# Key transfers ahead of the bias additions, split nine to seven, and one step of the recurrence half a half-tile later

## The chip, the core and the metric

The kernel runs on one core of one Trainium2 chip. The metric is the device time of one execution, in microseconds. The engines are named as in the profile: PE (TensorE, the matrix products), PEld (its weight loads), DVE (VectorE), ACT (ScalarE), POOL (GpSimd) and SP (SyncE, which here only issues transfers).

## The reference

A decoder trunk of two layers on 512 positions of width 1024, in float32. Layer 0 is a gated linear recurrence (HGRN2) with 16 heads of 128 x 128 state, in chunks; layer 1 is dilated windowed attention with a relative-position bias. Both have one in-projection, a gate and one out-projection. Of the recurrence, per head and chunk:

```
b = cumsum(log_f);  b_last = b[-1]
q_dec  = q * exp(b)
scores = causal(q_dec @ (k * exp(-b)).T)
o      = scores @ v + q_dec @ state
state  = exp(b_last) * state + (k * exp(b_last - b)).T @ v
o      = o * rsqrt(mean(o * o) + EPS)
```

The bias of the attention is a table row per bucket of distance, added to the logits of the second layer: `bias = bias_table[bucket]`.

## The kernel before, in words

Every engine has a program of its own, written out by hand in order, and semaphores join them. The 16 heads of a layer are done in four quads of four heads. The first three quads are a loop on each engine (so one body serves all three); the fourth is written out.

PE does the projections in float32 as three products each (high x high, low x high, high x low; line 566). A head of the first layer has three tiles of weights: forget gate, query, gate. A tile is 24 products on one of three banks `proj`, done in two halves of twelve. Between the halves of head h, `hg_body` puts a step of the recurrence of head h - 1 (`recurrence`): behind half 0 the scores (L779), behind half 2 the updates `keys.T @ v` (L803), behind half 3 the outputs (L814 and L817), behind half 4 the norm sum (L824 and L825). Halves 2 and 3 are the query tile.

The updates need the keys with positions and features exchanged. In the first three quads DVE turns blocks of 32 x 32 within the partitions (L1573, L1576), and 16 transfers of 12 KB, called strips here, put them where they belong (L307): eight issued by POOL and eight by SP, in `move_strips`. PE waits for both sums of arrivals (`keys_low`, `keys_high`) before L803. From the updates DVE makes the three states (L1548 to L1551), which the outputs read. DVE's program goes on behind them with the next head: its forget gate (L1558), the running sum (L1566), a split of weights into high and low (L1390), and then the low half of the square of the previous head's output (L1615, `osq_lo`), which the norm sum reads. ACT's program has, for the same stretch: the logarithm of the forget gate (L1190), two exponentials of the running sum (L1194, L1198), then the square (L1154) and its high half (L1156).

POOL also builds the table of the bias: 55 additions on rows of 16 partitions (L476), half of them ahead of the first quarter of transposed values (`turn_chunks(None)`), half behind, then the loop over the quads, then the stores of the table (L494 to L505), the first load of a head's bias (L453) and the transfers of the second layer's values (L529). SP loads all weights, in order, four tiles ahead, and issues its strips between two loads.

Of the kernel before, what the change touches and what calls it, by code (L numbers as in the profile page):

```python
# [32 lines left out]
ALU = mybir.AluOpType  # L33
# [8 lines left out]
KT = D // P  # L42
# [4 lines left out]
CH = 32  # L47
NC = P // CH
GROUPS = 3
# [9 lines left out]
EXT = 384  # L59
# [50 lines left out]
HG = Layer(0, 0, 0, 3, 1)  # L110
# [22 lines left out]
def program(nc, x, ln_g, hg_w_in, hg_lb, hg_norm, hg_w_out, at_w_in, at_w_out, rel_bias, final_g,  # L133
            consts, classes, relmask, out):
    ctx = ExitStack()
    with ctx:
        def sb(name, shape, dt=F32):
            return ctx.enter_context(nc.sbuf_tensor(name, shape, dt))
# [39 lines left out]
        turned_keys = turned_row[:, 0:(ST - 1) * P].rearrange("p (q b n) -> p q b n", q=NC, n=CH)  # L178
# [5 lines left out]
        kT = sb("kT", [P, ST - 1, P])  # L184
# [37 lines left out]
        ext_sb = qk[:, 0:4, :].rearrange("p a b -> p (a b)")[0:H, 0:GROUPS * EXT]  # L222
# [5 lines left out]
        relb_sb = bias_n[0:H, 0:GROUPS * BUCKETS]  # L228
# [15 lines left out]
        def sems(names):  # L244
            return [sem(n) for n in names.split()]
# [6 lines left out]
        ext_ready, ext_stored, bias_stored = sems("ext_ready ext_stored bias_stored")  # L252
# [18 lines left out]
        keys_turned, keys_low, keys_high = sems("keys_turned keys_low keys_high")  # L271
# [22 lines left out]
        def head(q, h):  # L294
            return q * HQ + h

        def by_transfer(last):
            return not last
# [1 line left out]
        def square_of(transfer):  # L300
            return tmp[:, 0, :] if transfer else enb[:, :]

        def move_strips(eng, to, moved):

            for c in to:
                for i in range(NC):
                    eng.dma_start(kT[c * CH:(c + 1) * CH, :, i * CH:(i + 1) * CH],  # L307
                                  turned_keys[i * CH:(i + 1) * CH, c, :, :]).then_inc(moved, 16)

        def own_keys(g):  # L310
            return g - (H - HQ) + 1

        def quads(eng, body):

            with eng.Fori(0, NQ - 1) as q:
                body(q, False)
            body(NQ - 1, True)

        def wait_turn(eng, met, signal, value):


            eng.wait_ge(signal, value)
            eng.sem_inc(met, 1)

        def wait_emptied(eng, layer, q, e):

            _, bank, before = layer.event(q, e)
            eng.wait_ge(bank_free[bank], before + 1)
# [43 lines left out]
        def _(sp):  # L372
# [13 lines left out]
            def load_after(layer, q, n, last):  # L386

                number, slot, _ = layer.tile(q, n)
                ahead = n + SLOTS
                if q is None:  # L390
                    where = (None, "value", ahead // 4, ahead % 4) if ahead < layer.pro else \
                        (0, *layer.kind(ahead - layer.pro, False))
                elif ahead < layer.quad_tiles(last):
                    what = layer.kind(ahead, last)
                    where = (q + 1 if what[0] == "value" else q, *what)
                elif not last:
                    where = (q + 1, *layer.kind(ahead - layer.T, False))
                elif layer is HG:
                    where, layer = (None, "value", 0, ahead - layer.quad_tiles(last)), AT
                else:  # L400
                    return
                wait_turn(sp, sp_met, w_ready, number + 1)
                load(slot, *tile_source(layer, 0 if where[0] is None else where[0], *where[1:], where[0] is not None))
# [19 lines left out]
            for layer in (HG, AT):  # L423
                for n in range(layer.pro):
                    load_after(layer, None, n, False)

                def body(q, last):
                    for n in range(layer.quad_tiles(last)):
                        load_after(layer, q, n, last)
                        h = (n - SLOTS) // HG.per_head  # L430
                        if layer is HG and n - SLOTS == h * HG.per_head and 0 <= h < HQ and by_transfer(last):
                            wait_turn(sp, sp_met, keys_turned, head(q, h) + 1)
                            move_strips(sp, range(NC // 2, NC), keys_high)
                quads(sp, body)

            sp.wait_ge(O_done, 2 * H)
# [12 lines left out]
        def _(pool):  # L449
# [11 lines left out]
            def turn_chunks(q):  # L461

                for s in (1, 3):
                    _, bank, filled = HG.event(q, s + (0 if q is None else HG.heads))
                    wait_turn(pool, pool_met, bank_free[bank], filled + 1)
                    for c in range(NC):
                        pool.dma_start(v_sb[0][c * CH:(c + 1) * CH, s, :],
                                       staged_hg[(NC - 1 - c) * CH:(NC - c) * CH, s // 2, :]).then_inc(v_turned[s // 2], 16)

            runs = list(bias_runs())  # L470
            for n, (g, bucket, first, count) in enumerate(runs):

                if n == len(runs) // 2:
                    turn_chunks(None)
                run = slice(g * EXT + first, g * EXT + first + count)
                ins = nc.gpsimd.tensor_scalar(ext_sb[:, run], ext_sb[:, run],  # L476
                                              relb_sb[:, bucket * GROUPS + g:bucket * GROUPS + g + 1], None, ALU.add)
            ins.then_inc(ext_ready, 1)

            def move_keys(q, h):  # L480

                wait_turn(pool, pool_met, keys_turned, head(q, h) + 1)
                move_strips(pool, range(NC // 2), keys_low)

            def hg_body(q, last):
                for h in range(HQ):
# [3 lines left out]
                    turn_chunks(q)  # L490
            quads(pool, hg_body)

            pool.wait_ge(ext_ready, 1)
            pool.dma_start(ext_dram.rearrange("g h e -> h g e"),  # L494
                           ext_sb.rearrange("h (g e) -> h g e", g=GROUPS)).then_inc(ext_stored, 16)
# [65 lines left out]
        def _(pe):  # L561
# [5 lines left out]
                                           start=(first and n == 0), stop=(last and n == 2))  # L567
                return ins

            def head_tile(layer, q, n, half, first=False):  # L570

                number, slot, _ = layer.tile(q, n)
                _, bank, before = layer.event(q, n)
                if half == 0:
                    pe.wait_ge(w_ready, number + 1)
                    pe.wait_ge(bank_free[bank], before)
                for k in range(half * KT // 2, (half + 1) * KT // 2):
                    if first:
                        pe.wait_ge(u_ready, k + 1)
                    ins = split_matmuls(proj[bank], lambda a: w[a][:, slot, k * P:(k + 1) * P],  # L580
                                        lambda b: u[b][:, k, :], k == 0, k == KT - 1)
                if half:
                    ins.then_inc(proj_done, 1)

# [207 lines left out]
            def updates(g, h, transfer):  # L792

                if h == 0:
                    for turned in v_turned:
                        pe.wait_ge(turned, (g // HQ + 1) * 16 * NC)
                if transfer:
                    pe.wait_ge(keys_low, 8 * NC * NC * (g + 1))
                    pe.wait_ge(keys_high, 8 * NC * NC * (g + 1))
                else:  # L800
                    pe.wait_ge(kT_ready, own_keys(g))
                for b in range(ST - 1):
                    ins = nc.tensor.matmul(p_U[:, b * P:(b + 1) * P], keys_of(b), v_sb[0][:, b, h * P:(h + 1) * P],  # L803
                                           start=True, stop=True)
                ins.then_inc(U_done, 1)
# [33 lines left out]
            def hg_body(q, last):  # L839
                for h in range(HQ):  # L840
                    for half in range(2 * HG.per_head):
                        head_tile(HG, q, HG.per_head * h + half // 2, half % 2, first=(h == 0 and half < 2))
                        if h:
                            recurrence(head(q, h - 1), h - 1, half, by_transfer(last))
                for half in range(KT):
                    if last:
                        out_column(HG, q, HG.heads + half // 2, HG.heads + half, half, range(HQ - 1))
                    else:
                        values(HG, q, 0, half // 2, half % 2)
                    recurrence(head(q, HQ - 1), HQ - 1, half, by_transfer(last))  # L850
                out_projection(HG, q, last)
            quads(pe, hg_body)

            for k in range(KT):
# [1090 lines left out]
def bias_runs():  # L1945

    for g in range(GROUPS):
        seen = [e for e in range(EXT) if distance(g, e) is not None]
        for bucket, run in itertools.groupby(seen, lambda e: int(bucket_of(np.array(distance(g, e))))):
            run = list(run)  # L1950
            assert run == list(range(run[0], run[-1] + 1))
            yield g, bucket, run[0], len(run)
# [36 lines left out]
```

## Time and profile before

| | |
|---|---|
| median of 3 runs | 1585.5 us (1585.32 to 1586.35) |
| the profiled execution | 1585.65 us |
| its span, first to last instruction | 1583.9 us |
| busy: PE, PEld, DVE, ACT, POOL | 1575.3, 1304.4, 813.3, 628.4, 417.2 us |
| granted clock of PE | 1.000 |

The profile is one execution. A row of its timeline gives the start and the duration of an instruction (or of a run of alike ones), and in brackets how long the engine was idle ahead of it and what ended that. A wait row gives the engine that waited, the engine or transfer that it waited for, the sum, the number of times and the longest. Durations of products are modelled and overlap; the distance between two starts is what a product costs.

### The profile page before, as it was taken

How to read it: one execution, taken by the hardware profiler on the slowest of the kernel's cores; microseconds unless marked ns; L12 is line 12 of the kernel's file. 1: busy time of each engine (PE TensorE's matmuls, PEld its weight loads, DVE VectorE, ACT ScalarE, POOL GpSimd, SP SyncE). 2: the span in 40 equal slices, each digit the busy share in tenths (PEclk: the TensorE clock that was granted, in tenths of full speed). 3: DMA queues.
4: the chain of work that ended last, by engine and by line, in shares of the span. 5: the costliest groups of instructions: out<-in, count | busy, mean ns of one | idle time of the engine just before them, and what ended most of it. 6: DMA issues, size and time to landing. Idle time of an engine off the chain costs nothing.

```text
span 1583.9 us, 23925 instructions
## 1 busy us (share of the span) xinstructions
PE 1575.3 (99%) x8611; PEld 1304.4 (82%) x8611; DVE 813.3 (51%) x1439; ACT 628.4 (40%) x1066; POOL 417.2 (26%) x790
## 2 busy tenths in 40 slices
PE   9999999999999999999999999999999999999998
PEld 8788888888887888888888888888888888888887
DVE  7784685586577733444333444433345441434445
ACT  6453453454354533333232333332343332233333
POOL 5621122122100092222173211248022225502210
PEclk9999999999999999999999999999999999999999
DMA  6334323333621354444344443435344433534421
GB/s 194 108 90 123 84 89 111 84 89 113 185 80 46 123 145 105 105 104 116 87 144 110 117 96 94 104 95 164 91 104 109 115 84 127 146 90 110 109 73 67
DMA packets 281990, 171.63 MB, mean 108 GB/s; under 512 B 72320, under 2 KB 254672, under 8 KB 281904
## 3 DMA queue, kind: packets, MB, share of 16 engines
q1 hardware_dynamic: 215200, 139.93, 31.6%
q0 software_dynamic: 24560, 29.42, 6.3%
q10 hardware_dynamic: 42144, 1.05, 1.5%
q8 instruction: 63, 1.03, 0.3%
q14 instruction: 23, 0.19, 0.0%
HBM read 144.37 MB, written 5.71 MB: 95 GB/s over the span
## 4 chain that ended last, share of the span: by engine, by line
PE 95%; DVE 1%; POOL 1%; ACT 1%; issue 0%; DMA 0%; ACTq 0%; POOLq 0%
PE proj L566 82%; PE inner L566 3%; PE inner L947 2%; PE inner L942 2%; PE inner L900 1%; PE inner L881 1%; PE inner L814 1%; POOL qk L476 1%; PE inner L817 1%; PE inner L803 1%; PE inner L779 1%; PE inner L896 0%; POOL kT L307 0%; PE inner L824 0%; PE inner L825 0%
## 5 line engine op out<-in xcount | busy, mean ns | idle before, releaser
L1390 DVE TENSOR_TENSOR w_lo<-raw,w_hi 128x1024 fp32r<-128x1024 f32 x252 | 307.4, 1221 | 465.7 <-ACT w_hi L994 462.6
L566 PE MATMUL proj<-u_hi,w_hi 128*128 128x512 f32 x1280 | 505.9, 395 | 0.0
L566 PE MATMUL proj<-u_lo,w_hi 128*128 128x512 f32 x1280 | 499.0, 390 | 0.0
L566 PE MATMUL proj<-u_hi,w_lo 128*128 128x512 f32 x1280 | 498.8, 390 | 0.0
L994 ACT ACTIVATE w_hi<-raw 128x1024 fp32r<-128x1024 f32 x252 | 265.3, 1054 | 190.0 <-PE proj L566 128.9
L566 PEld LDWEIGHTS proj<-u_hi,w_hi 128*128 128x128 f32 x1280 | 240.4, 188 | 53.4 <-issue 4.0
L566 PEld LDWEIGHTS proj<-u_hi,w_lo 128*128 128x128 f32 x1280 | 240.3, 188 | 51.5
L566 PEld LDWEIGHTS proj<-u_lo,w_hi 128*128 128x128 f32 x1280 | 240.5, 188 | 48.1
L540 POOL DMA_DIRECT2D rows<-qx x240 | 118.0, 500 | 254.6 <-DVE qx L1818 252.7
L566 PE MATMUL proj<-w_hi,u_hi 128*128 128x512 f32 x440 | 173.7, 395 | 0.0
L566 PE MATMUL proj<-w_hi,u_lo 128*128 128x512 f32 x440 | 171.4, 390 | 0.0
L566 PE MATMUL proj<-w_lo,u_hi 128*128 128x512 f32 x440 | 171.4, 390 | 0.0
L1328 ACT ACTIVATE qk<-proj 128x512 f32<-128x512 f32 x96 | 57.1, 594 | 238.6 <-PE proj L566 238.6
L520 POOL DMA_DIRECT2D v<-qk x192 | 103.3, 541 | 54.9 <-PE inner L947 54.2
L1254 ACT ACTIVATE rows<-rows,negm 128x160 f32<-128x160 f32 (+2 forms) x128 | 56.7, 444 | 140.3 <-DVE negm L1778 140.3
L307 POOL DMA_DIRECT2D kT<-rows x96 | 52.2, 552 | 214.7 <-DVE rows L1576 214.7
L453 POOL DMA_DIRECT2D bias_n<-bias_tiles x16 | 9.3, 578 | 341.3 <-DVE rows L1768 330.2
L566 PE MATMUL proj<-y_hi,w_hi 128*128 128x512 f32 x248 | 97.0, 391 | 0.7 <-DVE sg L1527 0.4
L566 PEld LDWEIGHTS proj<-w_hi,u_hi 128*128 128x128 f32 x440 | 82.6, 188 | 17.9 <-DVE w_lo L1390 0.9
L566 PEld LDWEIGHTS proj<-w_hi,u_lo 128*128 128x128 f32 x440 | 82.6, 188 | 17.5
L566 PE MATMUL proj<-y_hi,w_lo 128*128 128x512 f32 x248 | 96.6, 389 | 0.0
L566 PE MATMUL proj<-y_lo,w_hi 128*128 128x512 f32 x248 | 96.5, 389 | 0.0
(220 smaller groups left out, 1729.7 us busy)
## 6 DMA issues: line engine op xcount, KB each, us to landing
raw<-at_w_in SPq DMA_DIRECT2D x160, 512.0 KB, 4.3
raw<-hg_w_in SPq DMA_DIRECT2D x63, 512.0 KB, 4.1
rows<-qx POOLq DMA_DIRECT2D x240, 44.0 KB, 2.5
raw<-hg_w_out SPq DMA_DIRECT2D x16, 512.0 KB, 3.6
raw<-at_w_out SPq DMA_DIRECT2D x16, 512.0 KB, 4.8
v<-rows POOLq DMA_DIRECT2D x64, 64.0 KB, 2.3
v<-qk POOLq DMA_DIRECT2D x192, 16.0 KB, 3.2
v<-x SPq DMA_DIRECT2D x4, 512.0 KB, 6.1
```

The lines of the kernel that those rows point to most:

```text
L307: eng.dma_start(kT[c * CH:(c + 1) * CH, :, i * CH:(i + 1) * CH], turned_keys[i * CH:(i + 1) * CH, c, :, :]).then_inc(moved, 16)
L476: ins = nc.gpsimd.tensor_scalar(ext_sb[:, run], ext_sb[:, run], relb_sb[:, bucket * GROUPS + g:bucket * GROUPS + g + 1], None, ALU.add)
L520: pool.dma_start(v_sb[2][own:own + STEPS, r, :], staged(q, 2, s)[c * RES + r::CLASSES * RES, :]).then_inc(v_moved[s], 16)
L540: pool.dma_start(pT_far[j * CH:(j + 1) * CH, i, :, :], turned[i * CH:(i + 1) * CH, j, :, :])\
L566: ins = nc.tensor.matmul(bank[:, :], stationary(a), moving(b), start=(first and n == 0), stop=(last and n == 2))
L779: ins = nc.tensor.matmul(to, aft[:, b * P + c * CH:b * P + (c + 1) * CH], q_steps(b, 0, c, NC - c), start=True, stop=True)
L942: nc.tensor.matmul(p_O[:, c * P:(c + n) * P].rearrange("p (t i n) -> p t i n", t=n, n=CH), v_sb[0][:, c, h * P:(h + 1) * P], tiles(2 * c, ...
L947: ins = nc.tensor.matmul(by_class[:, r], v_sb[c][:, r, h * P:(h + 1) * P], tiles(i, 1)[:, 0], start=False, stop=(i == len(TILES) - 1), ski ...
L994: nc.scalar.activation(w["hi"][:, slot, :], raw[:, slot, :], ACT.Copy).then_inc(hi_ready, 1)
L1254: nc.scalar.activation(probs[:, i, 0:n], probs[:, i, 0:n], ACT.Exp, bias=negm[:, i:i + 1], accum_out=stat[:, i // ST, 1, b:b + 1]).then_in ...
L1328: nc.scalar.activation(o, src, ACT.Copy, scale=QSCALE if i in (Q0, Q1, Q2) else 1.0)\
L1390: nc.vector.tensor_tensor(w["lo"][:, slot, :], raw[:, slot, :], w["hi"][:, slot, :].bitcast(F32), ALU.subtract).then_inc(w_ready, 1)
```

## The change

Three edits. The second half of the bias additions is moved behind the loop over the quads. POOL issues nine of a head's 16 strips and SP seven. In the first three quads the updates of a quad's first head no longer stand between half 2 and half 3 of the second head but six products later, within half 3; the other heads' updates stay.

```diff
+        STRIPS = [(c, i) for c in range(NC) for i in range(NC)]
+        BY_POOL = 9
-        def move_strips(eng, to, moved):
+        def move_strips(eng, strips, moved):
 
-            for c in to:
-                for i in range(NC):
-                    eng.dma_start(kT[c * CH:(c + 1) * CH, :, i * CH:(i + 1) * CH],
-                                  turned_keys[i * CH:(i + 1) * CH, c, :, :]).then_inc(moved, 16)
+            for c, i in strips:
+                eng.dma_start(kT[c * CH:(c + 1) * CH, :, i * CH:(i + 1) * CH],
+                              turned_keys[i * CH:(i + 1) * CH, c, :, :]).then_inc(moved, 16)
...
-                            move_strips(sp, range(NC // 2, NC), keys_high)
+                            move_strips(sp, STRIPS[BY_POOL:], keys_high)
...
             runs = list(bias_runs())
-            for n, (g, bucket, first, count) in enumerate(runs):
-
-                if n == len(runs) // 2:
-                    turn_chunks(None)
-                run = slice(g * EXT + first, g * EXT + first + count)
-                ins = nc.gpsimd.tensor_scalar(ext_sb[:, run], ext_sb[:, run],
-                                              relb_sb[:, bucket * GROUPS + g:bucket * GROUPS + g + 1], None, ALU.add)
-            ins.then_inc(ext_ready, 1)
+            def add_bias(some):
+
+                for g, bucket, first, count in some:
+                    run = slice(g * EXT + first, g * EXT + first + count)
+                    ins = nc.gpsimd.tensor_scalar(ext_sb[:, run], ext_sb[:, run],
+                                                  relb_sb[:, bucket * GROUPS + g:bucket * GROUPS + g + 1], None, ALU.add)
+                return ins
+
+            add_bias(runs[:len(runs) // 2])
+            turn_chunks(None)
...
-                move_strips(pool, range(NC // 2), keys_low)
+                move_strips(pool, STRIPS[:BY_POOL], keys_low)
...
             quads(pool, hg_body)
 
+            add_bias(runs[len(runs) // 2:]).then_inc(ext_ready, 1)
...
-            def head_tile(layer, q, n, half, first=False):
+            def head_tile(layer, q, n, half, first=False, between=None):
...
+                    if between and k == half * KT // 2 + KT // 4 - 1:
+                        between()
...
-                    pe.wait_ge(keys_low, 8 * NC * NC * (g + 1))
-                    pe.wait_ge(keys_high, 8 * NC * NC * (g + 1))
+                    pe.wait_ge(keys_low, 16 * BY_POOL * (g + 1))
+                    pe.wait_ge(keys_high, 16 * (len(STRIPS) - BY_POOL) * (g + 1))
...
-                        head_tile(HG, q, HG.per_head * h + half // 2, half % 2, first=(h == 0 and half < 2))
-                        if h:
+                        shifted = h == 1 and by_transfer(last)
+                        head_tile(HG, q, HG.per_head * h + half // 2, half % 2, first=(h == 0 and half < 2),
+                                  between=(lambda: updates(head(q, 0), 0, True)) if shifted and half == 3 else None)
+                        if h and not (shifted and half == 2):
                             recurrence(head(q, h - 1), h - 1, half, by_transfer(last))
```

The order on POOL, before: the end of the additions and the start of the loop. `qk` is where the bias rows stand for now, `kT<-rows` are the strips.

```order
L476 TENSOR_SCALAR qk<-qk,bias_n 16x3
L476 TENSOR_SCALAR qk<-qk,bias_n 16x2 x2
L476 TENSOR_SCALAR qk<-qk,bias_n 16x1 x5
L315 UNCONDITIONAL_BRANCH
L315 ISA
L307 DMA kT<-rows 32x3x32 x8
```

After the change the loop follows the transposed values (`v<-qk`) at once, and its line numbers are one higher:

```order
L476 TENSOR_SCALAR qk<-qk,bias_n 16x21
L476 TENSOR_SCALAR qk<-qk,bias_n 16x16
L468 DMA v<-qk 32x512 x8
L316 UNCONDITIONAL_BRANCH
L316 ISA
L308 DMA kT<-rows 32x3x32 x9
```

The 28 additions that stood ahead of the branch now stand behind the loop, ahead of the store of the bias rows, and a head's strips on POOL are nine.

The order on PE, before, at the updates of a quad's first head, in the second head's query tile (bank `proj2`; `inner2` takes the updates): six of the twelve products of half 3 are shown behind L803.

```order
L566 MATMUL proj2<-u_hi,w_hi 128x512
L566 MATMUL proj2<-u_lo,w_hi 128x512
L566 MATMUL proj2<-u_hi,w_lo 128x512
L796 ISA
L798 REGISTER_ALU
L803 MATMUL inner2<-v0,kT 128x128 x3
L566 MATMUL proj2<-u_hi,w_hi 128x512
L566 MATMUL proj2<-u_lo,w_hi 128x512
L566 MATMUL proj2<-u_hi,w_lo 128x512
L566 MATMUL proj2<-u_hi,w_hi 128x512
L566 MATMUL proj2<-u_lo,w_hi 128x512
L566 MATMUL proj2<-u_hi,w_lo 128x512
```

And after the change, where L566, L803, L814 and L817 have become L570, L809, L820 and L823:

```order
L804 REGISTER_ALU
L805 REGISTER_ALU
L809 MATMUL inner2<-v0,kT 128x128 x3
L570 MATMUL proj2<-u_hi,w_hi 128x512
L570 MATMUL proj2<-u_lo,w_hi 128x512
L570 MATMUL proj2<-u_hi,w_lo 128x512
L570 MATMUL proj2<-u_hi,w_hi 128x512
L570 MATMUL proj2<-u_lo,w_hi 128x512
L570 MATMUL proj2<-u_hi,w_lo 128x512
L820 MATMUL inner3<-rows,v0 128x128 x2
L823 MATMUL inner3<-qx,state 128x128
L820 MATMUL inner3<-rows,v0 128x128
```

The updates have moved behind six products of half 3, and six instead of twelve lie between them and the outputs (L820). Each of the four updates of a quad has one register instruction more.

## Rows read from the trace of the kernel before

**Rows 1.** The page's busy times: engine, busy us, share, instructions.

```profile
PE   1575.3 (99%) x8611; PEld 1304.4 (82%) x8611; DVE 813.3 (51%) x1439; ACT 628.4 (40%) x1066; POOL 417.2 (26%) x790
```

**Rows 2.** Who waited for whom, PE alone: sum, times, longest.

```profile
PE inner L803 <- DMA kT<-rows: 1.3, 1, 1.3
```

**Rows 3.** Timeline of POOL, first quad: start us, us, instruction.

```profile
41.16 15.64 POOL L476 TENSOR_SCALAR qk<-qk,bias_n 16x12 f32<-16x12 f32 x28
56.74 4.60 POOL L307 DMA_DIRECT2D kT<-rows  x8
```

**Rows 4.** Timeline of the first quad, head 0's recurrence, PE and DVE.

```profile
54.75 0.77 PE L779 MATMUL inner<-qx,aft 128*32 128x128 f32 x32
55.16 0.27 DVE L1576 STREAM_TRANSPOSE rows<-rows 128x128 f32<-128x128 f32 x1
...
62.56 0.94 PE L803 MATMUL inner<-v,kT 128*128 128x128 f32 x6 [1.33 <-DMA kT<-rows]
...
70.43 0.39 PE L824 MATMUL inner<-osq_hi,ones_r 128*128 128x512 f32 x1
```

**Rows 5.** Timeline of DVE, second quad, behind the updates of head 0.

```profile
187.34 0.29 DVE L1548 COPY state<-inner 128x128 f32<-128x128 f32 x1 [2.33 <-PE inner L803]
...
188.05 0.35 DVE L1551 SCALAR_TENSOR_TENSOR state<-state,tail,inner 128x128 f32<-128x128 f32 x1
...
193.15 0.69 DVE L1615 TENSOR_TENSOR osq_lo<-tmp,osq_hi 128x512 fp32r<-128x512 f32 x1 [1.25 <-ACT osq_hi L1156]
...
198.82 0.27 DVE L1576 STREAM_TRANSPOSE rows<-rows 128x128 f32<-128x128 f32 x1
```

**Rows 6.** Timeline of the second quad, head 1: POOL's strips and the updates.

```profile
199.73 4.32 POOL L307 DMA_DIRECT2D kT<-rows  x8 [16.29 <-DVE rows L1576]
...
206.54 0.83 PE L803 MATMUL inner<-v,kT 128*128 128x128 f32 x6
```

**Rows 7.** The chain that ended last, first quad: start us, us, what.

```profile
60.80 1.72 DMA kT<-rows
```

**Rows 8.** Timeline of PE, second quad, head 0's recurrence.

```profile
180.16 0.77 PE L779 MATMUL inner<-qx,aft 128*32 128x128 f32 x32
...
186.47 0.83 PE L803 MATMUL inner<-v,kT 128*128 128x128 f32 x6
...
188.53 0.40 PE L566 MATMUL proj<-u_hi,w_hi 128*128 128x512 f32 x1
...
189.91 0.60 PE L814 MATMUL inner<-rows,v 128*128 128x128 f32 x4
...
194.24 0.39 PE L824 MATMUL inner<-osq_hi,ones_r 128*128 128x512 f32 x1
```

**Rows 9.** Timelines behind the loop over the quads: DVE and POOL.

```profile
392.53 0.69 DVE L1632 TENSOR_TENSOR hT<-hT,proj 128x512 f32<-128x512 f32 x1 [2.03 <-PE proj L566]
...
558.18 8.55 POOL L529 DMA_DIRECT2D v<-rows  x16 [142.71 <-ACT rows L1025]
```

**Rows 10.** DVE by line, 41 to 57 and 165 to 180.6 us.

```profile
L1589 DVE TENSOR_TENSOR aft<-rows 128x512 f32<-128x512 f32 x1 | 0.7, 682 | 0.0
...
L1589 DVE TENSOR_TENSOR aft<-rows 128x512 f32<-128x512 f32 x1 | 0.7, 679 | 0.0
```

**Rows 11.** Weight load issued at 400.4, and the split that reads it.

```profile
DMA to landing us min/median/max: 14.3/14.3/14.3
...
420.59 1.05 ACT L994 ACTIVATE w_hi<-raw 128x1024 fp32r<-128x1024 f32 x1
```

**Rows 12.** All strips by source line: POOL's issues (ns min/median/max), landing of both queues.

```profile
L307 POOL DMA_DIRECT2D kT<-rows x96: 547/547/737, 56.7 to 367.5; - x96
...
DMA to landing us min/median/max: 1.6/1.8/2.3
```

**Rows 13.** Timeline of the fourth quad, a norm sum that waits.

```profile
498.38 0.69 DVE L1615 TENSOR_TENSOR osq_lo<-rows,osq_hi 128x512 fp32r<-128x512 f32 x1 [2.08 <-ACT osq_hi L1156]
...
499.13 0.50 PE L824 MATMUL inner<-osq_hi,ones_r 128*128 128x512 f32 x1
```

## The prediction

> **What bounds the kernel now.** I read the page's busy table first: TensorE (PE) is busy for 1575.3 us, 99% of the span [rows 1]. So time can only come from PE's idle gaps, and be lost by making new ones. Next I read who waited for whom, for PE alone. Its longest wait is one of 1.3 us at L803, the state updates, for the transfers of the keys [rows 2]. Last I read the timeline around L803, in the first quad and then in an undisturbed one.
>
> In the first quad GpSimd (POOL) is still adding biases when the keys are ready. 28 additions run from 41.16 for 15.64 us, and its eight key transfers start only behind them, at 56.74 [rows 3]. The vector engine (DVE) had turned the keys by 55.16 + 0.27 = 55.43 [rows 4]. In the second quad POOL follows the same event by 199.73 - (198.82 + 0.27) = 0.64 us [rows 5, 6], so without the additions it would start at 56.07. The last transfer of POOL is issued at 60.80 and lands 1.72 us later, at 62.52 [rows 7], and PE's updates start at 62.56 [rows 4].
>
> What that wait costs is read from the distance between landmarks on PE. Scores (L779) to updates (L803) is 186.47 - 180.16 = 6.31 us in the second quad [rows 8], so in the first quad the updates were due at 54.75 + 6.31 = 61.06. They came 1.50 late. From L779 to the normalisation sum (L824) it is 14.08 us undisturbed [rows 8] and 70.43 - 54.75 = 15.68 in the first quad [rows 4]: 1.60 us lost in all, and nowhere regained. That is all the change can win.
>
> **The change part by part.**
>
> *Additions behind the loop.* The second half of the additions leaves the path of the first key transfers; POOL starts at 56.07. They run later, when POOL has issued the last transposed values of the third quad, and push the bias table's stores and the first bias load by some 15 us. Behind these POOL idles for 142.71 us [rows 9], so the delay is covered with over 120 us to spare. Beside them DVE adds output columns and idles 2.03 us before every second one [rows 9]. In the prologue the same DVE product took 682 ns beside the additions and 679 ns without them [rows 10], so I take no cost for DVE. The stores also hold back weight loads: one issued at 400.4 landed after 14.3 us, while the scalar engine wants it at 420.59 [rows 11]. Moved by 15 us, the stores meet the loads of the next quad; with the same 14.3 us there are still about 6 us left. Cost 0; if the cover were gone, PE would wait for weights, which its list of waits does not show now.
>
> *Nine and seven strips.* Eight issues on POOL take 4.32 us [rows 6], so the ninth starts 4.32 us behind the first. A transfer lands 1.6 to 2.3 us after its issue (median 1.8); an issue on POOL takes 547 ns in the median and 737 at most [rows 12]. SP's last issue falls away, so POOL's ninth is now the last to land. In the first quad this is 56.07 + 4.32 + 1.72 = 62.11. For the heads after the first, POOL's first issue lies 206.54 - 199.73 = 6.81 us ahead of the updates [rows 6]; six heads (the third and fourth of three quads) are like this one.
>
> *What a late signal costs PE.* The one late L824 of the trace gives the price: DVE finished its input at 498.38 + 0.69 = 499.07, PE started at 499.13, and that product took 0.50 us instead of the 0.39 us of rows 8 [rows 13]. So PE effectively continues at signal + 0.06 + 0.10.
>
> *The updates six products later.* In each of three quads the updates of the first head now split the second half of the second head's query tile. From L803 to L814 (the outputs) there were twelve products, and the seventh starts at 188.53, 1.38 us ahead of L814 [rows 8]. Six products ahead of L803 take as long. So L803 moves 1.38 us later, the outputs follow it 1.38 us sooner, and for PE alone nothing changes. But behind L803 hangs a chain on DVE and ACT. DVE runs in order; it sits idle 2.33 us until the updates are done, then makes the states (ready at 188.05 + 0.35 = 188.40), then starts the second head's forget gate, whose exponentials on ACT stand ahead of the first head's square. That square's rest is ready at 193.15 + 0.69 = 193.84 [rows 5]. This is 7.37 us after L803 starts [rows 8], and no link in it depends on the products that moved.
>
> Against it stands L824. PE reached it 7.77 us after L803; now it gets there after 7.77 - 1.38 = 6.39 us, and can go on only at 7.37 + 0.16 = 7.53. So a stall of 1.14 us appears that was not there: the old slack was 0.24. The outputs just pass: states are ready 1.93 us after L803, PE wants them at 3.44 - 1.38 = 2.06 us, a wait of at most 0.1 that the stall behind it swallows. Behind L824 the second head's keys come 0.24 us later against PE than now.
>
> *The sum.* Second and third quad: 1.38 - 1.38 + 1.14 = +1.14 us each. First quad: the updates start at 61.06 + 1.38 = 62.44; the keys, at 62.11 + 0.16 = 62.27, are just in time. L824 goes on at 62.44 + 7.53 = 69.97 instead of 70.43: -0.46. Together -0.46 + 2 x 1.14 = +1.82 us, since PE is busy from there to the end. The fourth quad has no transfers and is as before. Bounds: the stall of a quad lies between 1.0 (no product lengthened) and 1.25 us (0.2 for an exposed weight load), +-0.4 in all. The first quad's keys may land after 2.3 us, at 60.39 + 2.3 = 62.69, which costs 62.69 + 0.16 - 62.44 = 0.41 more. Twelve more register instructions on PE stand in front of the updates; PE works through queued products there and I take nothing, at most 0.05 us each.
>
> The profiled execution took 1585.65 us, 1.75 of them outside its span of 1583.9; the median of the three runs is 0.15 lower. So 1585.65 + 1.82 = 1587.5 for a profiled run, and 1587.3 for the median. No change can be told from this kernel's noise within 0.2%, which is 3.2 us.
>
> **The rivals.**
>
> *A: the stall does not appear.* If L824's input did not hang on L803 (if ACT could take the square earlier, for instance), the first quad would win its 1.60 us, and the total would be 1585.5 - 1.6 = 1583.9. Against it: DVE waits for the updates by name in the trace, and has everything else behind it. It also ends within 0.2%.
>
> *B: the keys stay late in the first quad.* If POOL does not start at 56.07, or the ninth strip lands late (after 2.3 us), PE waits 0.4 us at L803 in its new place: 1587.7. The trace allows it, since 62.44 - 62.27 = 0.17 us is all the margin. It hardly moves the time.
>
> *C: the ninth strip is late in every head; slower than before.* The limits for landing after issue: 1.89 us in the first quad's first head (62.44 - 0.16 - 60.39), 2.09 in the second heads (6.81 - 0.24 - 0.16 - 4.32), 2.33 in six others. With the longest landing seen and the longest issue, 2.3 + 0.19 = 2.49, the waits are 0.60 + 3 x 0.40 + 6 x 0.16 = 2.8 us, and the time 1587.3 + 2.8 = 1590.1. It is slower by over 0.2% once the ninth strip takes about 2.35 us everywhere (0.46 + 3 x 0.26 + 6 x 0.02 = 1.4 us more). Against it: 1.72 us in the wait that we saw, and a median of 1.8 over both queues.
>
> The Trainium skill has a rule that speaks for this rival (SBUF — State Buffer, Who interferes with whom): a transfer issued by GpSimd has its descriptors written by GpSimd, which is shut out while DVE runs an operation that takes the shared port, so moving work from SP's queue to POOL's exposes it to DVE. The trace does not bear it out so far: half of all 96 issues on POOL took exactly the shortest time, and the longest is 0.19 us more. The page's own example (about 620 ns alone, 3100 beside DVE) would make a ninth strip 2.5 us later; as an estimate from it, ten such waits of about 2 us would give some 1607 us.
>
> *How the numbers follow.* Forecast 0.68, A 0.13, B 0.08, C 0.07 (of it the page's own size under 0.01), anything else 0.04. The range leaves out A's full gain and C: from 1585.0 (half the stall) to 1588.8 (B, and stalls at their upper bound, and half a us of noise in the runs). Faster by over 0.2% needs more than twice the whole wait that can be won: 0.03. Slower by over 0.2% is C and a little: 0.08. The same: 0.89.
>
> **What would show it.** Right: no wait of PE at the updates of the first quad; a new wait of about 1 us for the square's rest at the norm sum of the first head, three times, in each of the first three quads; POOL's first transfer near 56.1; DVE idle before the first state copy about 1.4 us longer in the second and third quads. Wrong: a wait at the outputs over 0.2 us, waits for the keys in later heads, products lengthened at the out-projection, or a norm sum that starts without a wait.

## The result, and the profile after

The changed kernel takes 1604.4 us (median of 4 runs, 1603.93 to 1607.73), the kernel before beside it 1585.41 (4 runs, 1585.2 to 1586.35). The ratio is 1.0123, with an interval of 1.0106 to 1.0141: 19 us slower, outside the predicted range of 1585.0 to 1588.8 and outside the forecast of no change. The profiled execution took 1604.54 us with a span of 1602.9, against 1583.9 before.

The page's busy table of the changed kernel answers to [rows 1] (engine, busy us, share, instructions):

```profile
PE 1579.8 (99%) x8611; PEld 1304.6 (81%) x8611; DVE 813.3 (51%) x1439; ACT 628.2 (39%) x1066; POOL 415.2 (26%) x802
```

PE has as many instructions as before but is busy 4.5 us longer. The other 14.5 us of the span must be idle time of PE. Who waited for whom, PE alone (sum, times, longest), answers to [rows 2]:

```profile
PE inner L809 <- DMA kT<-rows: 13.3, 9, 2.9
PE inner L830 <- DVE osq_lo L1623: 2.4, 3, 0.8
```

L809 is the L803 of before, L830 the L824. The second row is the forecast stall at the norm sum, three times. The first was not forecast: instead of one wait of 1.3 us for the keys there are nine. Both together, less the old wait, are 13.3 + 2.4 - 1.3 = 14.4 us. With the 4.5 us of longer products that is 18.9 of the 19.0 us by which the span grew.

The chain that ended last (start us, us, what) says which transfers PE waited for. These are all its rows of keys; the three of the first quad come first, and [rows 7] has the one of before:

```profile
60.40 3.29 DMA kT<-rows
101.33 4.08 DMA kT<-rows
123.23 3.47 DMA kT<-rows
209.42 3.21 DMA kT<-rows
230.41 4.21 DMA kT<-rows
252.43 4.00 DMA kT<-rows
339.13 3.37 DMA kT<-rows
360.26 4.26 DMA kT<-rows
384.23 3.46 DMA kT<-rows
```

A strip that landed after 1.72 us at the same place now takes 3.2 to 4.3 us. Which strip is it? The strips of the third head, on the two queues, POOL first (timeline of the changed kernel: start us, us, instruction):

```profile
97.04 4.84 POOL L308 DMA_DIRECT2D kT<-rows  x9 [14.86 <-DVE rows L1584]
```

```profile
96.51 4.47 SPq L308 DMA_DIRECT2D kT<-rows  x7
101.32 0.39 SPq L385 DMA_DIRECT2D raw<-hg_w_in  x1
```

POOL's ninth is issued at the end of its row, at 101.33. SP, which has only seven strips, is through at 100.98 and issues its next weight load, 512 KB, at 101.32, within 0.02 us of the ninth strip. The same head before, SP first:

```profile
95.45 5.12 SPq L307 DMA_DIRECT2D kT<-rows  x8
100.90 0.39 SPq L384 DMA_DIRECT2D raw<-hg_w_in  x1
```

```profile
95.98 4.32 POOL L307 DMA_DIRECT2D kT<-rows  x8 [15.74 <-DVE rows L1576]
```

There POOL's last was issued at 100.30 - 0.55 = 99.75, and the load 1.15 us behind it. So the gap between the last strip and the load went from 1.15 us to none: POOL's last comes some 0.5 us later, counted from its first, and the load 0.64 us sooner, counted from SP's first (4.81 us instead of 5.45).

What the load does to the strip is seen in the transfers of that stretch (windows of the changed kernel; the last two columns are the mean busy share of the 16 DMA engines and GB/s):

```profile
101.00:102.00 1.00, 1.00 (x6) 0.84 (x5) 1.00 (x3) 0.77 (x2) 0.88 (x2) 1.00 0.25 45
102.00:102.50 0.50, 0.50 (x3) 0.39 (x3) 0.50 (x2) 0.00 (x0) 0.00 (x0) 1.00 0.43 76
102.50:103.00 0.50, 0.50 (x4) 0.42 (x3) 0.33 (x1) 0.14 (x1) 0.00 (x0) 1.00 0.99 188
...
104.50:105.00 0.50, 0.00 (x0) 0.00 (x0) 0.00 (x0) 0.50 (x1) 0.00 (x0) 1.00 1.08 361
```

About 1.2 us after the load's issue the DMA engines are full. A strip issued at 101.33 that took 1.7 us would land at 103.0, inside that. It lands at 105.41; the load lands 3.9 us after its issue, at 105.2. In the last of these rows PE, which stands first behind the window's length, is at 0.00.

The packets show who went first. Between 102.3 and 103.7 us every packet that starts is one of SP's queue (`q1`); from 103.7 to 105.5 the 32 packets of POOL's strip (`q0`) start, among those of the loads (transfers by queue: packets, MB, share of the 16 engines):

```profile
q1 hardware_dynamic: 138, 0.28, 89.4%
```

```profile
q0 software_dynamic: 32, 0.01, 2.5%
```

The last of the nine waits has an addition. POOL pauses between two strips, for nothing that the profile names, and PE then waits longest. SP issues its load there at 382.27, ahead of all four strips behind the pause, and they land after 3.3 to 4.1 us (timelines of the changed kernel, third quad, fourth head, POOL and PE):

```profile
382.62 2.15 POOL L308 DMA_DIRECT2D kT<-rows  x4 [1.90 <-issue]
```

```profile
384.32 0.39 PE L570 MATMUL proj<-w_lo,u_hi 128*128 128x512 f32 x1
384.55 0.39 PE L570 MATMUL proj<-w_hi,u_lo 128*128 128x512 f32 x1
387.81 1.32 PE L809 MATMUL inner<-v,kT 128*128 128x128 f32 x6 [2.88 <-DMA kT<-rows]
...
389.36 0.63 PE L570 MATMUL proj<-w_lo,u_hi 128*128 128x512 f32 x1
389.78 0.63 PE L570 MATMUL proj<-w_hi,u_lo 128*128 128x512 f32 x1
```

Ahead of the wait two products lie 0.23 us apart, behind it 0.42 to 0.43: the granted clock of that stretch is 0.50, TensorE's lower level of 1.2 GHz, and behind 392 us it is 1.00 again (windows, PE's clock in the third column from the right):

```profile
387.00:388.00 1.00, 0.19 (x1) 0.19 (x2) 0.00 (x0) 0.00 (x0) 0.00 (x0) 1.00 0.00 0
...
390.00:391.00 1.00, 1.00 (x3) 0.78 (x3) 0.23 (x1) 0.00 (x0) 0.00 (x0) 0.50 0.00 0
391.00:392.00 1.00, 1.00 (x4) 0.77 (x3) 0.00 (x0) 0.00 (x0) 0.00 (x0) 0.69 0.00 0
392.00:393.00 1.00, 1.00 (x6) 0.81 (x5) 0.00 (x0) 0.00 (x0) 0.00 (x0) 1.00 0.00 0
```

### The profile page after: what moved, and what is told of

The parts are those of the page before. It is cut to its first block, busy times and chain, and to the rows that moved or that the text cites. A ratio compares the mean times of both kernels' runs of the same rounds, so it can differ in the third digit from the quotient of the medians.

```text
span 1602.9 us, 23925 instructions
## 1 busy us (share of the span) xinstructions
PE 1579.8 (99%) x8611; PEld 1304.6 (81%) x8611; DVE 813.3 (51%) x1439; ACT 628.2 (39%) x1066; POOL 415.2 (26%) x802
## 4 chain that ended last, share of the span: by engine, by line
PE 84%; DVE 6%; ACT 2%; POOL 2%; DMA 2%; issue 2%; DVEq 0%; POOLq 0%; ACTq 0%
PE proj L570 72%; PE inner L570 3%; POOL kT L308 2%; DMA kT<-rows 2%; PE inner L955 2%; PE inner L950 2%; PE inner L908 1%; PE inner L889 1%; PE inner L809 1%; DVE rows L1574 1%; DVE w_lo L1398 0%; PE inner L820 0%; ACT rows L1198 0%; PE inner L904 0%; DVE qx L1594 0%
## 5 line engine op out<-in xcount | busy, mean ns | idle before, releaser
L570 PE MATMUL proj<-u_hi,w_hi 128*128 128x512 f32 x1280 | 505.8, 395 | 0.0
L570 PE MATMUL proj<-u_lo,w_hi 128*128 128x512 f32 x1280 | 499.0, 390 | 0.0
L570 PE MATMUL proj<-u_hi,w_lo 128*128 128x512 f32 x1280 | 498.7, 390 | 0.0
L570 PEld LDWEIGHTS proj<-u_hi,w_hi 128*128 128x128 f32 x1280 | 240.4, 188 | 53.5 <-issue 4.0
L570 PEld LDWEIGHTS proj<-u_hi,w_lo 128*128 128x128 f32 x1280 | 240.3, 188 | 51.5
L570 PEld LDWEIGHTS proj<-u_lo,w_hi 128*128 128x128 f32 x1280 | 240.5, 188 | 48.0
L570 PE MATMUL proj<-w_hi,u_hi 128*128 128x512 f32 x440 | 174.3, 396 | 0.0
L570 PE MATMUL proj<-w_hi,u_lo 128*128 128x512 f32 x440 | 171.9, 391 | 0.0
L570 PE MATMUL proj<-w_lo,u_hi 128*128 128x512 f32 x440 | 171.8, 391 | 0.0
L308 POOL DMA_DIRECT2D kT<-rows x108 | 58.3, 547 | 239.2 <-DVE rows L1584 237.1
L570 PEld LDWEIGHTS proj<-w_hi,u_hi 128*128 128x128 f32 x440 | 83.1, 189 | 18.0 <-DVE w_lo L1398 0.9
L570 PE MATMUL proj<-y_hi,w_hi 128*128 128x512 f32 x248 | 97.0, 391 | 0.7 <-DVE sg L1535 0.4
L570 PEld LDWEIGHTS proj<-w_hi,u_lo 128*128 128x128 f32 x440 | 82.9, 188 | 17.7
L570 PEld LDWEIGHTS proj<-w_lo,u_hi 128*128 128x128 f32 x440 | 83.0, 189 | 16.8 <-issue 0.2
L570 PE MATMUL proj<-y_hi,w_lo 128*128 128x512 f32 x248 | 96.6, 389 | 0.0
```

Source lines behind the costliest of these rows:

```text
L570: ins = nc.tensor.matmul(bank[:, :], stationary(a), moving(b), start=(first and n == 0), stop=(last and n == 2))
```

## The experiments

The theory after reading the trace was L: the last strip is late because SP's weight load starts together with it. Its rival was N: the ninth strip on POOL is late of itself, as rival C has it. The kernels e1, e2, e3 and e6 ran on one chip, with 1585.78 us for the kernel before; e4, e5 and e7 on another, with 1585.65.

**e1: the changed kernel with eight strips on each queue.**

```diff
-        BY_POOL = 9
+        BY_POOL = 8
```

> Changed kernel with the strips split eight to eight again; bias additions stay behind the loop, the updates of the first head stay six products later. Theory L (the ninth strip of POOL meets the weight load that SP issues in the same moment) and theory N (a ninth strip on POOL is slow in itself) both expect: no strip lands later than 2.3 us after its issue, no wait for the keys in the second and third quad, waits of 0.8 us at the norm sum of each quad's first head, 1587 us. A third theory (the later updates make the keys of the following heads late) expects waits for the keys to stay in most heads, and over 1595 us.

Measured: 1587.64 us (10 runs, 1587.08 to 1588.02), ratio 1.0011 [1.0001, 1.0020]. Of the two waits in PE's list only one is left:

```profile
PE inner L830 <- DVE osq_lo L1623: 2.4, 3, 0.8
```

The nine waits belong to the split alone. But L and N both say that; e1 takes away the ninth strip and puts the load back at once.

**e2: nine and seven, but SP's load held until POOL's strips have landed.** The added line is a wait on SP behind its seven strips.

```diff
                             move_strips(sp, STRIPS[BY_POOL:], keys_high)
+                            wait_turn(sp, sp_met, keys_low, 16 * BY_POOL * (head(q, h) + 1))
```

> Changed kernel with nine strips on POOL and seven on SP, but SP waits until POOL's strips have landed before it issues its next weight load. Theory L: the ninth strip lands 1.6 to 2.1 us after its issue, no wait for the keys in the second and third quad (at most 0.2), 1587 to 1588 us. Theory N: the ninth still lands after 3.2 to 4.3 us, waits of 0.8 to 1.7 us in most heads, 1602 us or more.

Measured: 1588.57 us (10 runs, 1588.29 to 1589.5), ratio 1.0020 [1.0011, 1.0030]. POOL's nine strips are issued as in the changed kernel, beside the same work on DVE. All strips by source line, the landing of both queues:

```profile
DMA to landing us min/median/max: 1.6/1.7/2.3
```

And who waited for whom on PE:

```profile
PE inner L831 <- DVE osq_lo L1624: 2.4, 3, 0.8
...
PE inner L810 <- DMA kT<-rows: 1.0, 1, 1.0
```

Eight of the nine waits are gone. The one left, 1.0 us, was not expected (at most 0.2), and the time lies 0.6 us above the expected range. It is that of the third quad's last head, where POOL pauses again:

```profile
369.83 2.15 POOL L308 DMA_DIRECT2D kT<-rows  x4 [1.89 <-issue]
```

Even there the ninth lands 1.65 us after its issue at 371.44; it is issued late. So a ninth strip lands in time if no load starts beside it. N is refuted, L stands.

**e6: the late strip without a ninth on POOL.** In the kernel before, POOL keeps eight strips and SP issues six. Two of the 16 strips are left out, and `kT` is set to zero once at the start, so the keys are incomplete; what is timed is when the load starts.

```diff
+        STRIPS = [(c, i) for c in range(NC) for i in range(NC)][:14]
+        BY_POOL = 8
...
-                              move_strips(sp, range(NC // 2, NC), keys_high)
+                              move_strips(sp, STRIPS[BY_POOL:], keys_high)
```

> Kernel before with eight strips on POOL and six on SP; two of the 16 strips are left out (their part of the keys stays at zero, set once at the start), so that SP's weight load comes two issues earlier, about 0.2 us ahead of POOL's eighth strip. Theory L: POOL's eighth strip lands 3 to 4.3 us after its issue instead of 1.7, and PE waits 0.3 to 1.2 us for the keys in most heads of the first three quads; 1589 to 1596 us. Theory N: the eighth lands after 1.6 to 2.1 us as before, no waits outside the first head, 1584.5 to 1585.5 us.

Measured: 1600.7 us (4 runs, 1598.92 to 1601.72), ratio 1.0093 [1.0076, 1.0109]. There is no ninth strip, and PE waits for the keys in eleven heads of twelve:

```profile
PE inner L807 <- DMA kT<-rows: 11.2, 11, 4.6
```

In the third head the load is issued at 105.63 (SP's timeline) and POOL's eighth strip at 105.74 (the chain):

```profile
105.63 0.39 SPq L385 DMA_DIRECT2D raw<-hg_w_in  x1
```

```profile
105.74 4.11 DMA kT<-rows
```

The twelfth is the second head of the first quad. There the load comes at 85.86, 0.36 us behind the eighth strip, and that strip (POOL's issue at 85.5) lands in 1.6 us:

```profile
L308 POOL DMA_DIRECT2D kT<-rows x1: 545/545/545, 85.5 to 85.5; - x1
...
DMA to landing us min/median/max: 1.6/1.6/1.6
```

So the load alone makes a strip late, and some 0.3 us of lead saved it here. The changed kernel shows the same exception in the same head: its ninth strip is issued there at 81.64, the load at 81.89, and PE does not wait. The time lies above what I expected. I had not counted on the first head, where POOL still adds biases ahead of its strips, so that the load (60.13) falls among them. The strip whose issue begins at 59.8 and ends at 60.5, behind the load's start, lands after 3.2 us, the next two after 4.0 and 4.9.

That first strip began 0.34 us ahead of the load and was late all the same; its issue took 0.75 us instead of 0.55. Counted from the end of the issue there is no exception. Of the 1704 strips in the nine traces 42 landed after 3.2 to 4.9 us, all of them POOL's, and these are exactly the strips whose issue ended 0.41 to 2.5 us behind the start of a load that was still in flight. The 31 whose issue ended 0.31 us behind it or less landed like the rest, within 2.5 us. No strip lies between 0.31 and 0.41.

PE waits 4.58 us in that first head, until 66.10, and its clock is at 0.50 already during the wait and behind it:

```profile
65.00:66.00 1.00, 0.00 (x0) 0.00 (x0) 0.00 (x0) 0.00 (x0) 0.00 (x0) 0.50 0.28 82
66.00:67.00 1.00, 0.90 (x4) 0.91 (x5) 0.00 (x0) 0.00 (x0) 0.00 (x0) 0.50 0.00 0
```

**e3: nine and seven alone**, with the additions and the updates as before. The edit is that of the strips in the diff of the change.

> Kernel before with only the split of the strips changed to nine and seven; bias additions and updates as before. Theories L and N: the ninth strip lands after 3.2 to 4.3 us in all heads but the first quad's second; waits of 0.5 us at the first heads of the second and third quad, 0.8 to 1.9 in the heads behind, 1.9 more in the first; no wait at the norm sum; about 1600 us. If the loss needed the later updates, 1586 to 1590 us.

Measured: 1606.79 us (4 runs, 1605.33 to 1608.71), ratio 1.0136 [1.0119, 1.0152]. Who waited for whom on PE:

```profile
PE inner L804 <- DMA kT<-rows: 16.3, 11, 4.8
```

The split alone costs 21 us, more than I expected and for the reason found in e6: a wait of 4.75 us in the first head, with the lower clock during it and behind it. There is no wait at the norm sum. Against e3 the two other edits win some: with the additions gone POOL starts 1 us sooner in the first head, and with the updates later in the first heads of the second and third quad the late strip (3.4 and 3.6 us in the changed kernel) is in time there.

e3 also shows what the lower clock cost the changed kernel. In the third quad's last head PE waits 2.96 us, as long as the 2.88 of the changed kernel, but its clock stays at 1.00 (timeline, and a window behind the wait):

```profile
390.52 0.93 PE L804 MATMUL inner<-v,kT 128*128 128x128 f32 x6 [2.96 <-DMA kT<-rows]
```

```profile
391.00:392.00 1.00, 1.00 (x9) 0.87 (x8) 0.48 (x2) 0.00 (x0) 0.00 (x0) 1.00 0.00 0
```

From there to the outputs, at 394.04, it takes 3.52 us; in the changed kernel, at the lower clock, it takes 5.13 (387.81 to 392.94).

**e4: the additions behind the loop alone**, eight strips each.

```diff
+            add_bias(runs[:len(runs) // 2])
+            turn_chunks(None)
...
+            add_bias(runs[len(runs) // 2:]).then_inc(ext_ready, 1)
             pool.wait_ge(ext_ready, 1)
```

> Kernel before with only the second half of the bias additions moved behind the loop. POOL's first strip starts near 56.1 instead of 56.7, SP's eighth strip is now the last to land, at about 62.1 instead of 62.5; PE's wait for the keys in the first quad shrinks from 1.3 to about 0.9 us, no other wait comes. 0.3 to 0.5 us faster: 1585.0 to 1585.3 us. If the additions slow the vector engine or the weight loads where they stand now, slower than 1586.5.

Measured: 1585.27 us (11 runs, 1584.91 to 1586.13), ratio 0.9998 [0.9989, 1.0007]. POOL starts at 55.89, the wait for the keys falls from 1.33 to 0.87 us, and the additions take 10.08 us at their new place instead of 15.64 [rows 3]:

```profile
61.90 0.91 PE L806 MATMUL inner<-v,kT 128*128 128x128 f32 x6 [0.87 <-DMA kT<-rows]
```

```profile
389.56 10.08 POOL L475 TENSOR_SCALAR qk<-qk,bias_n 16x12 f32<-16x12 f32 x28
```

What is left of the wait is SP's eighth strip, issued at 59.95 and landed 1.81 us later. The 0.4 us won cannot be told from no change by the times.

**e5: the later updates alone.**

```diff
-                        if h:
+                        shifted = h == 1 and by_transfer(last)
...
+                        if h and not (shifted and half == 2):
```

> Kernel before with only the updates of each quad's first head six products later; strips eight to eight, additions as before. The chain behind the updates makes PE wait about 0.8 us (1.14 with what the late start costs) at the norm sum of three first heads; the first quad's keys still land at about 62.5, so it wins only 0.2 us. 2.0 us slower: 1587.3 to 1587.8. If the stall at the norm sum were not caused by the shift, 1585.0 to 1585.8.

Measured: 1587.81 us (11 runs, 1587.26 to 1593.41), ratio 1.0017 [1.0008, 1.0026]. No wait for the keys, and the stall at the norm sum three times, as expected:

```profile
PE inner L826 <- DVE osq_lo L1619: 2.4, 3, 0.8
```

**e7: is POOL's pause a matter of the number of its transfers?** The pause of 1.9 us stands between the fifth and the sixth strip of the third quad's last head in the kernels with nine strips. In the kernel before, a pause of 2.90 us stands at the store of the bias rows. One thought was that it comes after so many transfers on POOL; e7 puts twelve small ones at the start of the kernel before, and waits for them there, which would bring it forward.

```diff
+            for i in range(12):
+                pool.dma_start(pad_dram[i:i + 1, :], ones[0:1, :]).then_inc(padded, 16)
```

> Kernel before with twelve small transfers more on POOL at its very start (rows of ones to a scratch in HBM that nothing reads). In the kernels so far POOL pauses 1.9 to 3.2 us ahead of its 129th transfer, wherever that stands. Theory count: the pause moves from the store of the bias rows to between the fourth and the fifth strip of the third quad's last head; PE waits 1 to 3 us for the keys there and nowhere else new; 1587 to 1590 us. Theory place (the pause belongs to the end of the loop, to loading its code): it stays at the store, 1585.3 to 1586 us.

Measured: 1585.57 us (10 runs, 1585.2 to 1586.45), ratio 0.9997 [0.9987, 1.0006]. The pause has stayed where it was:

```profile
393.70 0.52 POOL L499 DMA_DIRECT2D ext_rows<-qk  x1 [2.90 <-issue]
```

In the eight other kernels the paused transfer is the 129th that POOL issues; here it is the 141st. So the pause does not go by that count. Its time is the one that theory place expected, but that theory is not shown: with nine strips the pause stands inside the loop, and between 150 and 420 us no packet of an instruction queue moves, neither in e7 nor in the kernel before. What brings it on stays open.

## Why the prediction was wrong, point by point

**Nine and seven strips: the step that failed.** It reads "SP's last issue falls away, so POOL's ninth is now the last to land", and priced that landing at 1.72 us in the first quad and at 2.3 us at most. Both halves looked at the strips alone. What follows the strips on SP's queue is a weight load, and with one strip fewer it starts 0.64 us sooner, while POOL's last comes some 0.5 us later. The two meet, and the strip lands together with the 512 KB, after 3.2 to 4.3 us. The rows needed were at hand: in the kernel before the load's start stood 1.1 to 1.6 us behind that of POOL's last strip in eleven heads, and 0.35 us in the first. That a load's start is a limit, though, no row of before showed, since all 192 strips had landed within 2.3 us [rows 12]. The bound "1.6 to 2.3 us" was thus a bound of strips that no load had met, and the range was too narrow on that side.

**Rival C** had the place (the ninth strip, in nearly every head) and the sign, but neither the mechanism nor the size. With the longest landing seen before it gave 1590.1. The rule of the Trainium skill beside it (SBUF — State Buffer, Who interferes with whom) led to about 1607, which is near the measured time, yet not for its reason: in e2 nine strips on POOL land in time beside the same work of DVE, and POOL's issues in the changed kernel keep to their duration:

```profile
L308 POOL DMA_DIRECT2D kT<-rows x108: 545/545/595, 56.1 to 384.2; - x108
```

Another page of the Trainium skill bears on it (DMA: Bandwidth & Descriptors, Issuing engines are not separate DMA queues): transfers run on the same 16 engines and interleave, whichever engine issued them. This case agrees that they share the engines: the strip's 32 packets start among the loads' packets. What the trace adds is how long they are held back ahead of that, 1.4 us in the stretch shown, and the price above.

**The updates six products later: right, in place and size.** The landmarks of the second quad's first head in the changed kernel answer to [rows 8]:

```profile
184.20 0.77 PE L785 MATMUL inner<-qx,aft 128*32 128x128 f32 x32
191.88 0.83 PE L809 MATMUL inner<-v,kT 128*128 128x128 f32 x6
193.95 0.68 PE L820 MATMUL inner<-rows,v 128*128 128x128 f32 x4
...
199.30 0.50 PE L830 MATMUL inner<-osq_hi,ones_r 128*128 128x512 f32 x1 [0.81 <-DVE osq_lo L1623]
```

The updates come 7.68 us after the scores instead of 6.31 (1.37 later, forecast 1.38). The outputs come 9.75 us after the scores, as before. The norm sum starts 7.42 us after the updates, where 7.37 + 0.06 was forecast, and 15.10 us after the scores instead of 14.08; with 0.10 for the longer product the loss is 1.12 us, forecast 1.14. DVE idles 3.69 us ahead of the first state copy instead of 2.33, which is the 1.4 us more that was named as a sign.

**The first quad and the sum: right without the split.** With eight strips each (e1) the updates of the first quad come 7.68 us after the scores with no wait, and the norm sum 15.10 us after them, instead of 15.68: 0.58 gained, 0.10 lost again, 0.48 against a forecast of 0.46. Its time, 1587.64, is the forecast 1587.3 within its runs, and 1.86 us above the kernel before on the same chip, where 1.82 was forecast. So every term of the sum but one was what it was taken for. In the changed kernel this gain is lost too: the ninth strip lands at 60.40 + 3.29 = 63.69, against 62.11 forecast, and the updates that were due at 62.4 start at 63.8.

**The additions at no cost: right.** PE's list of waits has nothing new behind the loop, in the changed kernel as in e4; the additions are even shorter there.

**Rivals A and B** do not decide. A's condition is refuted: the stall appears. B's place, the first quad's keys, is one of the nine waits, but late by the load.

**What stays open:** what causes the 1.9 us pause on POOL, and so why it moves between kernels. In the changed kernel's third quad it accounts for some of the 2.88 us, and the lower clock behind that for about 1.6 us more (5.13 us from the updates to the outputs, against 3.52 in e3). Open as well is why the clock fell there and not in e3, since the two waits are of a length, and why the load's packets go ahead of a strip's.

## What to carry to other kernels

When transfers are moved from one queue to another, price what the shorter queue issues next, and how far ahead of it the last of the moved ones now lies; a bulk load that comes forward by half a microsecond can cost more than the moved transfer. A longest landing read from a trace holds for the company that the transfer had there. And when one edit does what was worked out, that says nothing of the edit beside it: here the split added 17 us (1604.4 against 1587.64 in e1) to a sum that otherwise came out, and of the three edits only the moved additions lost nothing.

## What the runs showed of the hardware that was not expected

- A 12 KB strip of POOL's queue whose issue began within 0.16 us of that of a 512 KB load on SP's queue, before or after it, landed after 3.2 to 4.5 us instead of 1.6 to 2.3. In all nine traces a strip was late just when its issue ended 0.41 us or more behind the start of a load in flight, and never when it ended 0.31 us behind it or less. In the stretch looked at, the DMA engines were full from about 1.2 us after the load's issue, and for 1.4 us only packets of SP's queue started.
- The granted clock fell to 0.50 within or just behind an idle time of PE of 2.88 us (changed kernel, 388.2 to 391.6), 4.58 (e6, 64.6 to 71.4) and 4.75 (e3, 64.6 to 71.4). At one of 2.96 us (e3) it stayed at 1.00, so the length of the idle time alone does not decide; at the other waits of the changed kernel, up to 1.7 us, it was 1.00 too.
- POOL pauses for 1.9 to 3.2 us ahead of one of its transfers in the third quad or behind it, for nothing that the profile names, and not by the count of its transfers (e7).
